# Moving the folded memory products behind the last value product, and handing out the weight buffers in order of release

## What was changed

- Both tiles p_ml and p_rs move from the folded queries' place to that of w_hi.
- The folded products move from between gml and gsb to behind KV[3]. beside(25) is called directly behind beside(24). psc.0 and psc.1 move into the second half of KV[3], ahead of its second and fourth bank; psc.2 comes ahead of the folded products and psc.3 behind them.
- The folded products signal twice, behind the second and behind the fourth tile; VectorE works on two tiles at a time. All later counts of ml_products are one higher.
- sb_scores(1) moves behind sums_transposed(1).
- The slots open from other pieces on, so that nearly every load from mlv.0 on has another slot; the slots over h (h_end) wait for the folded products as well.

```diff
-    p_ml, p_rs = r("p_ml", [P, TT, MLH * OWN]), r("p_rs", [P, TT, MLH * OWN])
-    sp_w_at = r.o
+    p_ml, p_rs = (at(n, [P, TT, MLH * OWN], F32, w_hi_at + 8192 * i) for i, n in enumerate(("p_ml", "p_rs")))
+    sp_w_at = qt_at + 8192
...
-    W_LO = slots("w_lo", w_hi_at + 8192 * SPLIT, piece_at["mlv"], piece_at["mlv"] + 3)
-    H_END = slots("h_end", S1 + 8192 * 2, piece_at["mlv"] + 1, piece_at["pml"])
-    OVER_OWN = slots("own", conv_at, piece_at["mlv"] + 2, piece_at["up0"] + 2)
-    OVER_D = slots("d", wif_at, piece_at["pml"] + 1)
-    OVER_X = slots("x", S0, piece_at["psb"], piece_at["psb"] + 1)
-    OVER_U = slots("u", S1, piece_at["psb"] + 3)
-    OVER_UT = slots("uT", S1 + 8192, piece_at["up0"] + 1)
-    OVER_K = slots("k", post, piece_at["up0"] + 3, piece_at["up1"])
-    W_HI = slots("w_hi", w_hi_at, piece_at["up1"] + 3, piece_at["down0"])
+    W_LO = slots("w_lo", w_hi_at + 8192 * SPLIT, piece_at["mlv"] + 3, piece_at["pml"] + 2)
+    H_END = slots("h_end", S1 + 8192 * 2, piece_at["psb"], piece_at["psb"] + 1)
+    OVER_OWN = slots("own", conv_at, piece_at["mlv"] + 2, piece_at["psb"] + 3)
+    OVER_D = slots("d", wif_at, piece_at["out2"])
+    OVER_X = slots("x", S0, piece_at["out2"] + 1, piece_at["out2"] + 2)
+    OVER_U = slots("u", S1, piece_at["out2"] + 3)
+    OVER_UT = slots("uT", S1 + 8192, piece_at["up1"])
+    OVER_K = slots("k", post, piece_at["up1"] + 1, piece_at["up1"] + 2)
+    W_HI = slots("w_hi", w_hi_at, piece_at["down0"] + 3, piece_at["up2"])
     OVER_PE = slots("pe", pe_at, N_PIECES)
-    OVER_V = slots("v", post + 8192 * 2, piece_at["down0"] + 1, piece_at["down0"] + 2)
+    OVER_V = slots("v", post + 8192 * 2, piece_at["up2"] + 1, piece_at["up2"] + 2)
...
-                sp.wait_ge(half_done, N_HALVES - (slot in (W_LO[0], H_END[0])))
+                sp.wait_ge(half_done, N_HALVES - (slot == W_LO[0]))
+                if slot in H_END:
+                    sp.wait_ge(s("ml_products"), 4)
...
         beside(24)
-
-
-        pe.wait_ge(freed["act"], KV[2]["free_at"])
+        beside(25)
+
+        def beside_values(i, j):
+            if (i, j) > (0, 1):
+                beside(24 + 4 * i + j)
+            if i == 1 and j % 2:
+                if j == 1:
+                    pe.wait_ge(s("branch_out"), 1)
+                    pe.wait_ge(s("sigmoids"), 3)
+                own_piece("psc", j // 2, by_conv, SUM[1])
+
+        gemm(KV[3], Hh, Hl, before_bank=beside_values)
+        own_piece("psc", 2, by_conv, SUM[1])
+
+        pe.wait_ge(freed["act"], KV[3]["free_at"])
         for t in range(TT):
...
-        last.then_inc(s("ml_products"), 1)
-        beside(25)
-        pe.wait_ge(s("ml_stages"), 4)
-        gemm(KV[3], Hh, Hl, before_bank=lambda i, j: (i, j) > (0, 1) and beside(24 + 4 * i + j))
-        beside(32)
-
-        pe.wait_ge(s("branch_out"), 1)
-        pe.wait_ge(s("sigmoids"), 3)
-        for i in range(2):
-            own_piece("psc", i, by_conv, SUM[1])
+            if t % 2:
+                last.then_inc(s("ml_products"), 1)
+        own_piece("psc", 3, by_conv, SUM[1])
 
         pe.wait_ge(s("ml_stages"), 5)
-        pe.wait_ge(freed["act"], KV[3]["free_at"])
...
         sums_transposed(0)
         pe.wait_ge(s("ml_rden"), 1)
         sums_transposed(1)
-        own_piece("psc", 2, by_conv, SUM[1])
+        sb_scores(1)
         pe.wait_ge(s("uT_dve"), 1)
         sums_transposed(2)
         pe.wait_ge(s("uT_dve"), 2)
         sums_transposed(3)
-        own_piece("psc", 3, by_conv, SUM[1])
...
-        dve.wait_ge(s("ml_products"), 3)
         for i in range(2):
+            dve.wait_ge(s("ml_products"), 3 + i)
             ins = dve.tensor_tensor(p_ml[:, 2 * i:2 * i + 2, :], bank[4 + i][:, :].rearrange("p (t n) -> p t n", t=2),
                                     d_ml[:, 2 * i:2 * i + 2, :], ALU.mult)
             if i == 0:
                 line.then(ins)
-        ins.then_inc(s("ml_stages"), 1)
-        dve.wait_ge(s("ml_stages"), 4)
-        for t in range(TT):
-            line.mark(dve.tensor_tensor(by_head(p_ml[:, t, :]), by_head(p_ml[:, t, :]), mask_of(1, t, MLH), ALU.mult))
-        line.settle()
-        for t in range(TT):
+            else:
+                ins.then_inc(s("ml_stages"), 1)
+                dve.wait_ge(s("ml_stages"), 4)
+            for t in (2 * i, 2 * i + 1):
+                line.mark(dve.tensor_tensor(by_head(p_ml[:, t, :]), by_head(p_ml[:, t, :]), mask_of(1, t, MLH), ALU.mult))
+            line.settle()
+            for t in (2 * i, 2 * i + 1):
```

More of the change, by code:

```diff
@@ L618, in _ @@
             elif slot in OVER_X:
-                sp.wait_ge(s("ml_products"), 5)
+                sp.wait_ge(s("ml_products"), 6)
                 sp.wait_ge(s("x_own"), 32)
@@ L1361, in sb_values @@
             last.then_inc(s("sb_pv"), 1)
[L1363 to L1367, removed]
         def sums_transposed(r):
@@ L1388, in value_piece @@
             last.then_inc(pieces_used, 1)
+        pe.wait_ge(s("u_act"), 2)
+        sb_scores(0)
+        pe.wait_ge(s("u_dve"), 2)
         sums_transposed(0)
@@ L1832, in _ @@
         values_out(1)
-        act.wait_ge(s("ml_products"), 4)
+        act.wait_ge(s("ml_products"), 5)
         for a in range(2):
@@ L2433, in _ @@
                 line.then(ins)
-        ins.then_inc(s("ml_stages"), 1)
-        dve.wait_ge(s("ml_stages"), 4)
-        for t in range(TT):
-            line.mark(dve.tensor_tensor(by_head(p_ml[:, t, :]), by_head(p_ml[:, t, :]), mask_of(1, t, MLH), ALU.mult))
-        line.settle()
-        for t in range(TT):
-            ins = dve.tensor_scalar(p_rs[:, t, :], p_ml[:, t, :], rstd_x[:, t:t + 1], None, ALU.mult)
-            if t < TT - 1:
-                line.mark(ins)
+            else:
[5 more added lines that the diff above has]
+            for t in (2 * i, 2 * i + 1):
+                ins = dve.tensor_scalar(p_rs[:, t, :], p_ml[:, t, :], rstd_x[:, t:t + 1], None, ALU.mult)
+                if t < TT - 1:
+                    line.mark(ins)
         line.settle()
@@ L2456, in gated @@
             product.then_inc(s("merged"), 1)
-        dve.wait_ge(s("ml_products"), 5)
+        dve.wait_ge(s("ml_products"), 6)
         for a in range(2):
             dve.tensor_copy(u_ml[:, 1, CH * a:CH * a + CH], bank[4 + a][:, :]).then_inc(s("u_dve"), 1)
-        dve.wait_ge(s("ml_products"), 6)
+        dve.wait_ge(s("ml_products"), 7)
         line.then(dve.tensor_scalar(den[:, 4:6], bank[TR[1]][:, 0:2], -1.0, None, ALU.mult))
```

## The computation

```python
h = rmsnorm(x, norm_mix_g)
proj = h @ w_in          # ml_q,k,v,o  ml_i,f  sc_b,c,u  sb_q,k,v  g_ml,g_sc,g_sb
h_tilde = mlstm(ml_q, ml_k, ml_v, i_pre, f_pre)      # 4 heads of 256
y_ml = head_rmsnorm(sigmoid(ml_o) * h_tilde, ml_norm_g, 4)
y_sc = sc_b * causal_conv3(sc_c * sc_u, conv_w)
y_sb = stick_breaking(sb_q, sb_k, sb_v)              # 16 heads of 64
merged = (sigmoid(g_ml) * (y_ml @ w_ml_proj) + sigmoid(g_sc) * (y_sc @ w_sc_proj)
          + sigmoid(g_sb) * (y_sb @ w_sb_proj))
x = x + merged @ w_out
x = x + square(relu(rmsnorm(x, norm_mlp_g) @ w_up)) @ w_down
return rmsnorm(x, norm_final_g)
```

## Baseline

| | us |
|---|---|
| median of 3 runs | 745.92 (745.25 to 746.79) |
| the profiled execution, its own time | 748.42 |
| its span, core 5 (all cores: 741.4 to 746.6) | 746.6 |
| TensorE busy, matmul | 690.4 (92%) |
| VectorE, ScalarE, GpSimd busy | 335.8, 230.0, 175.9 |
| DMA | 150.38 MB, mean 201 GB/s |

### Profiler output for the unedited kernel

The page is one execution under the profiler, slowest core; times in us unless marked ns, Lnnn a source line. Parts: engine busy times, 40 slices in busy tenths (PEclk is TensorE's granted clock), DMA queues, the critical chain, the costliest instruction groups (busy, mean ns, idle before and its releaser), DMA issues.

```text
span 746.6 us, 9513 instructions; the slowest of 8 cores (741.4 to 746.6 us)
## 1 busy us (share of the span) xinstructions
PE 690.4 (92%) x3884; PEld 429.0 (57%) x3884; DVE 335.8 (45%) x655; ACT 230.0 (31%) x410; POOL 175.9 (24%) x87
## 2 busy tenths in 40 slices
PE   1879999999998999999997999999999999899964
PEld 0457667777885667667555555555577567433311
DVE  6675996253787677763235141113220037610000
ACT  3524324333308787740123122111010146401000
POOL 2502631120129991025303122222020000000000
PEclk9999999999999999999999999999999999999999
DMA  8998333111340531049446759588893999999994
GB/s 256 322 289 285 128 115 112 57 56 59 112 112 21 165 114 44 1 159 312 150 170 181 230 170 293 174 283 275 245 326 125 305 298 330 340 321 309 342 322 150
DMA packets 52765, 150.38 MB, mean 201 GB/s; under 512 B 3945, under 2 KB 5481, under 8 KB 52722
## 3 DMA queue, kind: packets, MB, share of 16 engines
q1 hardware_dynamic: 44480, 134.63, 56.1%
q10 hardware_dynamic: 8242, 15.15, 6.6%
HBM read 145.03 MB, written 4.46 MB: 200 GB/s over the span
## 4 chain that ended last, share of the span: by engine, by line
PE 76%; issue 11%; DVE 6%; DMA 3%; ACT 3%; ACTq 1%; SPq 0%; POOLq 0%; POOL 0%; DVEq 0%
PE psum L775 33%; PE psum L1116 10%; PE psum L1016 4%; DMA raw<-in_ada_w 2%; PE psum L843 2%; PE psum L1008 2%; PE psum L1319 2%; PE psum L1059 2%; PE psum L992 2%; PE psum L982 2%; PE psum L1299 2%; PE psum L1346 1%; PE psum L1128 1%; PE psum L1184 1%; PE psum L1336 1%
## 5 line engine op out<-in xcount | busy, mean ns | idle before, releaser
L681 POOL TENSOR_TENSOR rstd<-stat,neg_half 128x1 f32<-128x1 f32 (+5 forms) x17 | 29.3, 1722 | 366.5 <-DVE stat L2060 223.8
L775 PE MATMUL psum<-w_hi,h_hi 128*128 128x512 f32 (+1 forms) x256 | 104.6, 408 | 1.8 <-DVE h_lo L2034 1.8
L775 PE MATMUL psum<-w_hi,h_lo 128*128 128x512 f32 (+1 forms) x256 | 100.0, 391 | 0.0
L775 PE MATMUL psum<-w_lo,h_hi 128*128 128x512 f32 (+1 forms) x256 | 99.9, 390 | 0.0
L670 POOL TENSOR_TENSOR w_lo<-raw,w_hi 128x2048 fp32r<-128x2048 f32 x11 | 51.0, 4643 | 122.6 <-DVE w_hi L1934 122.6
L775 PEld LDWEIGHTS psum<-w_hi,h_hi 128*128 128x128 f32 x256 | 48.1, 188 | 23.7 <-issue 10.9
L775 PEld LDWEIGHTS psum<-w_lo,h_hi 128*128 128x128 f32 x256 | 48.1, 188 | 10.4
L775 PEld LDWEIGHTS psum<-w_hi,h_lo 128*128 128x128 f32 x256 | 48.1, 188 | 10.2 <-issue 1.0
L2005 DVE TENSOR_SCALAR steps<-keys,thr 128x512 bf16<-128x512 f32 x112 | 52.5, 544 | 2.4 <-PE psum L843 2.4
L1116 PE MATMUL psum<-raw,h_own 128*64 128x512 f32 x208 | 49.2, 602 | 0.0
L696 POOL TENSOR_SCALAR steps<-keys,thr 128x512 bf16<-128x512 f32 x16 | 35.4, 2217 | 53.7 <-PE psum L843 46.6
(11 more groups left out here) (469 smaller groups left out, 1268.0 us busy)
## 6 DMA issues: line engine op xcount, KB each, us to landing
raw<-in_w_in SPq DMA_DIRECT2D x43, 1024.0 KB, 9.6
raw<-in_ada_w SPq DMA_DIRECT2D x12, 1024.0 KB, 16.7
raw<-in_w_out SPq DMA_DIRECT2D x7, 1024.0 KB, 7.3
slot_pe<-in_w_in SPq DMA_DIRECT2D x7, 1024.0 KB, 10.8
bias_scratch<-bias_out ACTq DMA_DIRECT2D x16, 256.0 KB, 4.5
raw<-in_w_sc_proj SPq DMA_DIRECT2D x4, 1024.0 KB, 10.5
bias<-bias_scratch ACTq DMA_DIRECT2D x12, 256.0 KB, 3.8
slot_h_end<-in_w_in SPq DMA_DIRECT2D x3, 1024.0 KB, 10.9
```

What stands on the lines that cost most here:

```text
L681: pool.tensor_tensor(rstd[:, a:a + n], stat[:, a:a + n], neg_half[:, 0:n], ALU.pow).then_inc(s("rstd_ready"), 1)
L775: last = pe.matmul(out, lhs, rhs, start=(i == 0 and k == 0 and a == 0), stop=(i == c["halves"] - 1 and k == HK - 1 and a == 2))
```

## Timing with the edit

About level: a run takes 0.43% less time than it did.

The changed kernel takes 742.59 us (median of 11 runs), the kernel before 745.92 in the same 11 rounds; the ratio is 0.9957, its 95% interval 0.9942 to 0.9972. The change makes the kernel 0.4% faster, some 3.2 us. The forecast was 740.8, 5.1 us less than before.

The account below looks back on a forecast made before the run. It took late weight loads in the tail as the bound. Core 2 at 740.3, 6.3 us below 746.6, plus 1.2 for the clock gave -5.1: 745.92 - 5.1 = 740.8 us; range 737.6 to 744.6, the forecast's own 739 to 743.

Parts of the forecast that it names:

- The tail's worth: Tail from up0.0 to the folding matmul: 59.7 us unstalled, so 13.9 (core 5) and 11.7 us (core 2) to be had.
- The gsb term: TensorE waits for the loads of gsb.0 and gsb.1, now straight behind gml: 2.0 us lost, bounds 0 and 3.
- the sum: Whole kernel, worked out on cores 5 and 2: -6.3 + 1.2 = -5.1 us, core 2 becoming the slowest.
- Banks: Folded products overwrite banks that ScalarE empties, with only psc.2 between: 0.4 us lost, bounds 0.3 and 0.6.
- the product chain: VectorE's product, mask and scaling behind the folded products, half of it under psc.3: 0.5 us lost, bounds 0.3 and 1.
- the first later keys: TensorE idle ahead of them, as psc.2 and psc.3 no longer fill the softplus wait: 3.0 us lost, bounds 2 and 4.
- The clock: One stretch at a lower TensorE clock after idle time, on the slowest core: 1.2 us lost, bounds 0 and 3 x 1.7.
- 1: Whole kernel: gsb loads in time and no stretch cold, -8.3 us, 737.6 us; chance 10%.
- 2: Tail: the loads still set the end, at 3.3 us a load, 743.0 us; chance 12%.
- 4: Load queue: loads don't come forward, the hole of 568 moves to 592 and grows, end stays at 745.9; chance 5%.
- 3: TensorE's idle times at gsb, products and later keys: cold stretches at 1.7 us each, five make it slower, 748.1; chance 5%.
- the difference to the median: Last step: profiled execution's 748.42 us lies 2.5 above the median 745.92, so the -5.1 us was taken from the median.

Follow-up runs that it names:

- halved loads: Kernel before, each of the 20 loads of up2 to down3 bringing half the bytes, matmuls unchanged: ratio 0.9849, runs 733.60 to 735.37 us.
- the table set: One ScalarE table set with Exp and Ln, loaded once ahead of the softplus: 0.9890 and 0.9882 in the changed kernel, 0.9998 in the kernel before.
- the filling: Changed kernel with eleven 128x128 matmuls on ones in the idle time before the first later keys: ratio to the kernel before 0.9923.
- the gsb edit: Changed kernel with gsb.0 and gsb.1 ahead of the second bank of the last value product, not its first: ratio to the kernel before 0.9933.
- the halved loads after: Changed kernel with half the bytes in 17 of the 20 loads of up2 to down3: 741.22 us, from one run.

## Afterwards

### Why the prediction was right, and where its size was off

- The bound: right. Loads set the tail before (halved loads: 0.9849) and don't after (no piece of the tail waits for one; the table set gains nothing before and 0.7% after).
- The tail's worth, 59.7 us from up0.0 to the folding matmul: 59.65.
- The loads: mlv.0 and psb.0 forecast at 558 and 594, measured at 556.68 and 592.93 on a core that is a us ahead. The new hole at 592 to 600 is there at 588 to 596. The margin of two us at the end was real: with TensorE some 4 us faster it was used up, and single pieces of w_down are waited for.
- TensorE's losses, one by one. The gsb term was 2.0 and came out at 1.0 to 1.3 on four of the eight cores and at 0 on the others, cores 5 and 2 of the sum among them; in the two profiles of the table set alone, with the same order, it is up to 2.5 and 1.6. Banks 0.4 (0.29), the product chain 0.5 (0.4). Ahead of the first later keys TensorE waits 3.37 us; over all four units 5.3, against 2.4 before, so the change costs 2.9 where 3.0 was forecast.
- TensorE's losses, together: right in size, partly by luck. On core 7 it is 133.37 us from gml.2 (540.60) to up0.0 (673.97). Before, core 5 took 667.63 - 541.46 = 126.17, and core 2, whose gml.2 stands below it, 669.36 - 543.19, the same:

```profile
541.46 3.65 PE L1116 MATMUL psum<-raw,h_own 128*64 128x512 f32 x16
```

```profile
543.19 3.65 PE L1116 MATMUL psum<-raw,h_own 128*64 128x512 f32 x16
```

  So the loss is 7.2 us, where 5.9 + 1.2 were forecast. But the waits and the clock that the rows show make 5.8 of it: gsb was 1 us too dear, and 1.4 us that no row shows as a wait were put at nothing ("the same matmuls run before and after, so only idle time counts"). On core 0, with neither the gsb wait nor the low clock, it is 4.6 us with 3.8 of waits; I haven't traced what the rest is.
- The cores: the sum followed cores 5 and 2 and had up0.0 at 673.5 and 675.3. There it came at 670.05 and 668.58. The slowest cores are now 7 and 4, at 673.97 and 673.91. Which core is last changes from execution to execution, so the agreement holds for the slowest core and not for the two that were worked out.
- The clock: forecast as one loss of 1.2 us on the slowest core. It was there on five of eight cores, among them the two slowest, and cost 1.2 us on both. That one stretch would come and not none or two was a guess.
- Rivals. 1 (no clock loss, gsb in time) didn't happen; the filling and the gsb edit each take one half of its conditions and both stay above 737.6. 2 and 4 are excluded by the tail without waits and by the closed hole. 3 stayed far off: none to two low stretches a core between 540 and the end of the tail, not five.
- The size: 5.1 us were forecast, 3.2 measured. The sum gave a slowest span of 740.3 + 1.2 = 741.5; the changed kernel's eight runs have 739.0 to 742.7, with a median of 740.4. So the end was right within a us or so. The last step is the weak one, "I carry the difference to the median". With the 1.8 us between a span and its run's time 741.5 makes 743.3, 0.7 above the measured 742.59; with the 2.5 us carried over the forecast was 1.8 below. Carrying them is right for what made the profiled execution of before late ahead of the tail, and wrong for what its loads added, since the new end is worked out from the time at which TensorE reaches the tail. Both seem to be in it. Core 2 had reached gml.2 at 543.19, where the slowest cores in the profiles with the new order are at 540.0 to 541.8; core 5, the slowest, was not late there. How the 2.5 us divide stays open.

### What to carry to other kernels

When a tail waits for a queue that is served in order, look for the first time that the queue ran dry, and change the order in which buffers come free together with the list that hands them out: one without the other can cost more than both gain. Work that is moved forward was cover where it stood: list what waits behind its old place, since a tail that no longer waits can't absorb that idle time. And an edit that gains nothing now, as the table set did, is worth another try once the bound has moved.

### What the runs showed of the hardware

- An idle time of 3.37 us on TensorE was followed by a stretch at a lower clock on five of eight cores in one profile, on six in another (the halved loads after) and on all eight in a third (gsb later); 2.23 us of idle time on two, four, four and five of eight in the four profiles that have it. The same idle time on other cores of the same execution left the clock at 1.00. Behind the 3.37 us such a stretch cost 1.1 to 1.3 us in 17 of these 19 cases, and 2.4 and 2.5 in the other two. Eleven small matmuls in the gap (22 in the trace, 2.72 us) kept the clock at 1.00 on all eight.
- A low stretch also stands behind up0.0's wait for the row, two waits of 0.79 and 0.49 us with only a transpose and a folding matmul between them: on cores 1, 2 and 3 of the changed kernel up0.0 takes 3.2 to 3.5 us instead of 1.94. None of them was the slowest.
- ScalarE's table loads took 1.28 us each; two of them made 2.6 of the 5.9 us of a softplus unit. With a set that holds Exp and Ln none was left between 604 and 650.
